# The output matrix loaded and split inside the attention block instead of at the start of the output block

## What was changed

The load of the output matrix and its split move into the attention block. The loads go over buffers that are no longer read there; GpSimd does all eight casts and subtractions. The buffers of the split matrix (`wo`, `wo_raw`, `whi`, `wlo`) are placed from the base of the attention block's memory, and `WO_AT` says at which place each row block lies. The second buffer of value pages moves, the fourth pair's values go into the buffer of the key pages, and the new keys are copied to `knew` first. The attention halves of token tiles 0 and 1 are split by ScalarE and VectorE in the loop over pairs, at k = 2. In the output block the row blocks are taken in natural order, attention first, so TensorE waits for a tile's convolution half only at the fifth.

```diff
@@ -103,6 +103,7 @@
...
+WO_AT = (2, 3, 6, 7, 0, 1, 4, 5)
...
@@ -134,8 +135,15 @@
         m["page_rep"] = sb_in(whole, "page_rep", [P, 2 * NB], I32)
         m["neghalf"] = sb_in(whole, "neghalf", [P, 1])
 
+        F32R = mybir.dt.float32r
+        with ExitStack() as product:
+            m["whi"] = sb_in(product, "whi", [P, 2, D], F32R)
+            m["wlo"] = sb_in(product, "wlo", [P, 2, D], F32R)
+            m["wo"] = sb_in(product, "wo", [P, KC, 2, D], F32R)
+        with ExitStack() as product:
+            m["vpage1"] = sb_in(product, "vpage1", [P, 2, RUN * P])
+            m["wo_raw"] = sb_in(product, "wo_raw", [P, KC, 2, D])[:, :, 1, :]
         with ExitStack() as qkv:
-            F32R = mybir.dt.float32r
             with ExitStack() as indexer:
 
@@ -1247,12 +1256,12 @@
     lnv = sb_in(st, "lnv", [P, 2, RT])
     rwide = sb_in(st, "rwide", [P, GRP * P])
     spread = sb_in(st, "spread", [P, 3, P])
+    knew = sb_in(st, "knew", [P, NB * NT])
 
     LNJ = 4 * NH + 1
     LNB = NBLK // 2
     sq = mask[:, MK_OFF[LNB]:MK_OFF[LNB] + 2 * CC * 384].bitcast(F32).rearrange("p (c t) -> p c t", c=CC)
-    vpage1 = up[:].rearrange("p g x -> p (g x)")[:, 0:2 * RUN * P].rearrange("p (b n) -> p b n", b=2)
-    vpage = [vpage0, vpage1]
+    vpage = [vpage0, m["vpage1"], vpage0, kpage]
 
     prob = kpT[:].rearrange("p s n -> p (s n)").rearrange("p (s n) -> p s n", n=SEQ)
@@ -1301,6 +1310,11 @@
     s_nm = sem("a_nm")
     s_y = sem("a_y")
     s_done = sem("a_done")
+    s_wo = [sem(f"a_wo{i}") for i in range(2)]
+    s_oh = sem("a_oh")
+    s_ol = m["s_ol"] = sem("a_ol")
+    s_ah = m["s_ah"] = sem("a_ah")
+    s_al = m["s_al"] = sem("a_al")
 
 
     heads = [(i, g, kv) for i in reversed(range(NBLK)) for g in range(GRP) for kv in range(NKV)]
@@ -1346,6 +1360,29 @@
             for b in range(NB):
                 sp.dma_start(vnew[:, b, :], v[b * NT:(b + 1) * NT, RT - 1, :]).then_inc(s_vn, 16)
 
+            wo_rows = a["w_out"].rearrange("(k p) n -> k p n", p=P)
+
+            def load_out(q, s):
+                sp.dma_start(wo_raw[:, WO_AT[q], :], wo_rows[q]).then_inc(s, 16)
+
+            load_out(0, s_wo[0])
+            load_out(1, s_wo[0])
+            sp.wait_ge(s_s, NHD)
+            load_out(2, s_wo[1])
+            load_out(3, s_wo[1])
+            sp.wait_ge(s_oh, 2)
+            sp.wait_ge(s_m, NHD)
+            sp.wait_ge(s_var, len(TCH))
+            sp.wait_ge(s_o, NHD // NKV)
+            sp.wait_ge(s_vn, 16 * NB)
+            sp.wait_ge(s_z, 2)
+            sp.wait_ge(s_bq, NKV)
+            for q in range(4, 7):
+                load_out(q, s_wo[0])
+            sp.wait_ge(s_oh, 4)
+            sp.wait_ge(s_ss, NPAIR)
+            load_out(7, s_wo[1])
+
         @block.gpsimd
         def _(pool):
             def load(cache, dst, b, s):
+            def split_out(q, s, n):
+
+                pool.wait_ge(s, n)
+                nc.gpsimd.tensor_copy(wo[:, WO_AT[q], 0, :], wo_raw[:, WO_AT[q], :]).then_inc(s_oh, 1)
+                pool.wait_ge(s_oh, q + 1)
+                nc.gpsimd.tensor_tensor(wo[:, WO_AT[q], 1, :], wo_raw[:, WO_AT[q], :], wo[:, WO_AT[q], 0, :],
+                                        ALU.subtract).then_inc(s_ol, 1)
+
             nc.gpsimd.memset(bq[:], 0.0).then_inc(s_z, 1)
+            nc.gpsimd.tensor_copy(knew[:], kT[:, SEQ:T]).then_inc(s_z, 1)
             for b in range(2):
                 load(a["cache_k"], kpage[:, b, :], b, s_kp[b])
-            for b in range(4):
-                if b == 2:
-                    pool.wait_ge(s_ow, 16 * 4 * PH)
-                load(a["cache_v"], vpage[b // 2][:, b % 2, :], b, s_vp[b // 2])
+            for b in range(2):
+                load(a["cache_v"], vpage[0][:, b, :], b, s_vp[0])
             for b in range(2):
                 pool.wait_ge(s_kp[b], 16)
-                pool.wait_ge(s_vp[b], 32)
-            pool.wait_ge(s_z, 1)
+            pool.wait_ge(s_vp[0], 32)
+            pool.wait_ge(s_z, 2)
 
             def inverse_sigma(n):
                 pool.wait_ge(s_ve, n + 1)
@@ -1397,6 +1441,10 @@
                 if r >= 6:
                     pool.wait_ge(s_rs, r - 5)
                 split_query(r)
+                if r < 4:
+                    pool.wait_ge(s_ql, NKV * (r + 1))
+                    split_out(r - 2, s_wo[0], 32)
+                    pool.wait_ge(s_ol, r - 1)
                 if r >= 5:
                     pool.wait_ge(s_ql, NKV * (r + 1))
                     inverse_sigma(r - 5)
@@ -1407,14 +1455,25 @@
                     load(a["cache_k"], kpage[:, b % 2, :], b, s_kp[b % 2])
 
 
+            def load_values(pr):
+                for b in (2 * pr, 2 * pr + 1):
+                    load(a["cache_v"], vpage[pr][:, b % 2, :], b, s_vp[pr % 2])
+
             load_keys(1)
-            for k in range(NPAIR):
-                if 1 <= k < NPAIR - 1:
-                    pool.wait_ge(s_so, k)
-                    for b in (2 * k + 2, 2 * k + 3):
-                        load(a["cache_v"], vpage[(k + 1) % 2][:, b % 2, :], b, s_vp[(k + 1) % 2])
-                if k + 2 < NPAIR:
-                    load_keys(k + 2)
+            pool.wait_ge(s_bq, NKV)
+            load_values(1)
+            load_keys(2)
+            split_out(2, s_wo[1], 32)
+            split_out(3, s_wo[1], 32)
+            pool.wait_ge(s_so, 1)
+            load_values(2)
+            load_keys(3)
+            split_out(4, s_wo[0], 80)
+            split_out(5, s_wo[0], 80)
+            pool.wait_ge(s_kt, NB * NPG // 4)
+            load_values(3)
+            split_out(6, s_wo[0], 80)
+            split_out(7, s_wo[1], 48)
 
         @block.scalar
         def _(act):
@@ -1495,7 +1554,16 @@
             exponentials(0)
             for e in range(PT + 2, 2 * PT):
                 take_pages(e)
+            def attn_high(i):
+                act.wait_ge(s_am, NBLK)
+                act.wait_ge(s_so, 2)
+                nc.scalar.copy(whi[:, 0, i * CC * P:(i + 1) * CC * P].rearrange("p (c t) -> p c t", c=CC),
+                               moT[:, 0:CC, i * P:(i + 1) * P]).then_inc(s_ah, 1)
+
             for k in range(NPAIR):
+                if k == 2:
+                    attn_high(0)
+                    attn_high(1)
                 if k + 1 < NPAIR:
                     exponentials(k + 1)
                 if k + 2 < NPAIR:
@@ -1624,12 +1692,14 @@
                 pe.wait_ge(s_ke, PT * (pr + 1))
                 if pr >= 1:
                     pe.wait_ge(s_sp, pr)
+                else:
+                    pe.wait_ge(s_z, 2)
                 for c, (s, n) in enumerate(key_chunks(KEYS)):
                     nc.tensor.matmul(bank[c][:, 0:n], repb[:, pr, :], maskS[:, s:s + n], start=True, stop=False,
                                      skip_group_check=True)
                     for b2 in range(2):
                         b = 2 * pr + b2
-                        keys = kpT[:, b2, s:s + n] if s < PAST else kT[:, SEQ + b * NT:SEQ + (b + 1) * NT]
+                        keys = kpT[:, b2, s:s + n] if s < PAST else knew[:, b * NT:(b + 1) * NT]
                         last = nc.tensor.matmul(bank[c][b2 * HD:(b2 + 1) * HD, 0:n],
                                                 bq[:, b, :, :, :].rearrange("p k g t -> p (k g t)"), keys,
                                                 start=False, stop=True, skip_group_check=True)
@@ -1656,7 +1726,7 @@
                 for j in range(NPG + 1):
                     w = P if j < NPG else NT
                     for b2 in range(2):
-                        vals = vpage[pr % 2][:, b2, j * P:(j + 1) * P] if j < NPG else vnew[:, 2 * pr + b2, :]
+                        vals = vpage[pr][:, b2, j * P:(j + 1) * P] if j < NPG else vnew[:, 2 * pr + b2, :]
                         last = nc.tensor.matmul(bank[7][b2 * HD:(b2 + 1) * HD, 0:P],
                                                 probST[0:w, j, b2 * HD:(b2 + 1) * HD], vals,
                                                 start=(j == 0), stop=(j == NPG))
@@ -1785,6 +1855,13 @@
                     y = conv[:, c, t0:t0 + w]
                     nc.vector.tensor_tensor(y, y, gate[:, q % CC, 0:w], ALU.mult).then_inc(s_done, 1)
 
+            def attn_low(i):
+                dve.wait_ge(s_ah, i + 1)
+                nc.vector.tensor_tensor(wlo[:, 0, i * CC * P:(i + 1) * CC * P].rearrange("p (c t) -> p c t", c=CC),
+                                        moT[:, 0:CC, i * P:(i + 1) * P],
+                                        whi[:, 0, i * CC * P:(i + 1) * CC * P].rearrange("p (c t) -> p c t", c=CC),
+                                        ALU.subtract).then_inc(s_al, 1)
+
             def maximum(k):
                 dve.wait_ge(s_ss, k + 1)
                 nc.vector.tensor_reduce(sm[:, 0, k:k + 1], ps[:, 0:5, :].rearrange("p b n -> p (b n)")[:, 0:KEYS],
@@ -1804,6 +1881,9 @@
                     nc.vector.tensor_copy(probST[0:w, 4 * q:4 * q + nj, :],
```

(66 more changed lines are left out.)

## The computation

```python
def prompt_attention(q, k, v, qi, wi, ki, topk):
    ...
        idx, valid = index_topk(qib, wib, ki, pos, topk)
        return sparse_attend(qb, gather_rows(k, idx), gather_rows(v, idx), valid)
...
def sample_attention(q, k, v, qi, wi, ki, pool_k, pool_v, pool_ik, page_table, topk):
    ...
    k_past = pool_k.reshape(-1, N_KV_HEADS, HEAD_DIM)[phys]
    v_past = pool_v.reshape(-1, N_KV_HEADS, HEAD_DIM)[phys]
    ...
    return sparse_attend(q, k_sel, v_sel, valid)
...
def mix_and_mlp(x, attn_o, conv_o, w_out, g_mix_post, g_mlp_pre, w_up, w_down, g_mlp_post):
    m = jnp.einsum('bte,ed->btd', jnp.concatenate([attn_o, conv_o], axis=-1), w_out)
    x = x + rmsnorm(m, g_mix_post)
    h = rmsnorm(x, g_mlp_pre)
    f = jnp.einsum('btf,fd->btd', jnp.square(jax.nn.relu(jnp.einsum('btd,df->btf', h, w_up))), w_down)
    return x + rmsnorm(f, g_mlp_post)
```

## Where the time went without the edit

| what | us |
|---|---|
| median of 3 executions | 1678.25 |
| lowest, highest | 1670.65, 1679.81 |
| the profiled execution's own time | 1670.35 |
| its span | 1668.6 |
| TensorE matmuls busy in the span | 1536.3 |
| VectorE / ScalarE / GpSimd busy | 705.1 / 612.4 / 417.9 |
| mean granted TensorE clock | 0.967 of full speed |

### Its profile

How to read it: one execution, slowest core, us unless ns; L and a number is a source line. 1 busy time by engine, 2 the same in 40 slices (tenths; PEclk the granted TensorE clock), 3 DMA queues, 4 the chain that set the end, 5 groups by cost and what they waited for, 6 DMA issues and landing times.

```text
span 1668.6 us, 22157 instructions
## 1 busy us (share of the span) xinstructions
PE 1536.3 (92%) x8544; PEld 1278.9 (77%) x8544; DVE 705.1 (42%) x1322; ACT 612.4 (37%) x1092; POOL 417.9 (25%) x432
## 2 busy tenths in 40 slices
PE   3798888998979999885999999999999999999995
PEld 2356625663468877454879999999999999999995
DVE  1234916777976544246454222222222222222224
ACT  3112725888325765474433112121212212030211
POOL 2132100112594221104332212121212121212124
PEclk9999998999989998997999999999999999999998
DMA  6011104143007000337001111111111111111112
GB/s 208 19 37 24 49 11 119 60 68 67 7 3 224 36 2 1 119 134 246 0 1 51 44 46 47 43 42 46 49 39 50 38 50 38 50 38 50 39 45 101
DMA packets 92884, 97.66 MB, mean 59 GB/s; under 512 B 14822, under 2 KB 80438, under 8 KB 90500
## 3 DMA queue, kind: packets, MB, share of 16 engines
q1 hardware_dynamic: 89324, 75.71, 15.5%
q0 software_dynamic: 3488, 20.98, 3.4%
HBM read 85.55 MB, written 11.45 MB: 58 GB/s over the span
## 4 chain that ended last, share of the span: by engine, by line
PE 51%; DVE 1%; POOL 1%; DMA 1%; issue 0%; ACT 0%; SPq 0%; DVEq 0%; POOLq 0%; ACTq 0%
PE ps L2185 17%; PE ps L2187 17%; PE ps L2186 17%; PE ps L2219 0%; POOL y L2069 0%; DVE wo L2291 0%; DVE y L2366 0%; DMA wo_raw<-in_w_out 0%; DMA out_y_p<-y 0%; POOL wlo L2030 0%; PE ps L2271 0%; DVE xlo L2282 0%; DVE wlo L2287 0%; DVE y L2376 0%; SPq L1979 0%
## 5 line engine op out<-in xcount | busy, mean ns | idle before, releaser
L2030 POOL TENSOR_TENSOR wlo<-wraw,whi 128x1024 fp32r<-128x1024 f32 x62 | 149.0, 2403 | 573.1 <-ACT whi L2083 573.1
L2186 PE MATMUL ps<-xlo,whi 128*128 128x384 f32 (+1 forms) x768 | 250.3, 326 | 0.0
L2185 PE MATMUL ps<-hhi,whi 128*128 128x384 f32 (+1 forms) x720 | 235.1, 327 | 0.8 <-POOL wlo L2030 0.8
L2187 PE MATMUL ps<-hhi,wlo 128*128 128x384 f32 (+1 forms) x720 | 235.2, 327 | 0.0
L2186 PE MATMUL ps<-hlo,whi 128*128 128x384 f32 (+1 forms) x720 | 234.9, 326 | 0.0
L2083 ACT CAST whi<-wraw 128x1024 fp32r<-128x1024 f32 x62 | 65.2, 1052 | 296.5 <-PE ps L2187 293.8
L2343 DVE TENSOR_TENSOR rel<-rel 128x384 f32<-128x384 f32 (+1 forms) x96 | 51.5, 537 | 283.6 <-ACT rel L2160 283.6
L2186 PEld LDWEIGHTS ps<-xlo,whi 128*128 128x128 f32 x768 | 144.2, 188 | 0.0
L2160 ACT ACTIVATE rel<-ps 128x384 f32<-128x384 f32 (+1 forms) x96 | 45.3, 473 | 264.3 <-PE ps L2187 264.3
L2185 PEld LDWEIGHTS ps<-hhi,whi 128*128 128x128 f32 x720 | 135.2, 188 | 1.1 <-POOL wlo L2030 1.1
L2187 PEld LDWEIGHTS ps<-hhi,wlo 128*128 128x128 f32 x720 | 135.2, 188 | 0.0
(11 more groups left out here) (304 smaller groups left out, 2860.8 us busy)
## 6 DMA issues: line engine op xcount, KB each, us to landing
wraw<-in_w_up SPq DMA_DIRECT2D x32, 512.0 KB, 4.0
wraw<-in_w_down SPq DMA_DIRECT2D x32, 512.0 KB, 3.4
x<-in_x SPq DMA_DIRECT2D x16, 512.0 KB, 10.0
w<-in_w_rows SPq DMA_DIRECT2D x2, 2048.0 KB, 11.3
w<-in_w_u SPq DMA_DIRECT2D x2, 2048.0 KB, 10.5
wo_raw<-in_w_out SPq DMA_DIRECT2D x8, 512.0 KB, 6.2
out_y_p<-y SPq DMA_DIRECT2D x8, 512.0 KB, 2.6
up<-by_channel SPq DMA_DIRECT2D x32, 86.0 KB, 4.0
```

Of the source, the lines that this page charges most:

```text
L2030: nc.gpsimd.tensor_tensor(wlo_of(j, last), raw[:], whi_of(j, last), ALU.subtract).then_inc(s_wlo, 1)
L2185: nc.tensor.matmul(o, wh, xh, start=first, stop=False)
L2186: nc.tensor.matmul(o, wh, xl, start=False, stop=False)
L2187: return nc.tensor.matmul(o, wl, xh, start=False, stop=last)
```

## Forecast, written ahead of the run

The prediction took TensorE to bound the output stage, except at its start, where it waits for the output matrix's load and split. Its terms, -18 + 3 + 3 = -12 us from 1678.25 and a little more for scatter, gave 1664 us, range 1653 to 1673.

## Timing with the edit

Faster: a run takes 1.1% less time than it did.

| | before | after |
|---|---|---|
| median | 1678.07 us (7 executions) | 1657.09 us (7 executions) |
| lowest to highest | 1670.65 to 1679.81 | 1653.13 to 1664.50 |
| profiled execution, its span | 1670.35, 1668.6 | 1657.09, 1655.3 |
| last attention write starts | 751.81 | 750.41 |
| first output product starts | 764.37 | 751.36 |

The ratio of after to before is 0.9891, with a 95% interval from 0.9863 to 0.9918: 18 us less, 14 to 23. The traces differ by 13.3 us and the medians by 21. An execution of either kernel falls into one of two groups some 8 us apart, by what TensorE's clock does inside the attention block. The trace of before is of the quick group and the median of before is of the other, so this text compares stretches of traces, or group with group.

A forecast was written before the change was run, and what follows sets the result against it.

The forecast's parts named there:

- load and split are what holds TensorE at the start of the output block: Start of output block: without load and split there, the first half tile ends at 759 to 763, gaining 16 to 20 us.
- the wait for the gain row: Before tile 2 in the output block: gain load ends near 777, tile 1 near 775, about 3 us lost.
- the eight splits on GpSimd and the two attention splits: Attention block: six of GpSimd's eight splits fall in the sample pairs; with two attention splits there, 3 us lost.
- The 1.2 to 3.4 us range: Attention block: GpSimd's subtraction also stretches VectorE's operations, 1.2 to 3.4 us for one form.
- The cast, estimated at 1.3 us: Each GpSimd split inside attention: about 1.3 us for its cast, an estimate from 64x512 query casts of 0.65.
- 3.5 MB more traffic: Attention block: pages of keys and values still come ahead of use, though 3.5 MB more flow there.
- The sum in the stretch: Output start, gain row wait and sample pairs together: -18 + 3 + 3 = -12 us from 1678.25.
- The predicted time of 1664 us: Whole kernel: -12 us from 1678.25 and a little more for scatter, range 1653 to 1673; faster by over 0.5% at 0.82.

## Review

### Why the prediction was right, and which terms were off

The main cause: TensorE no longer waits for the output matrix at the start of the output block. Before, the first product came 12.6 us behind the last attention write, and the first half tile (24 products) was then starved piece by piece and mostly at half clock, so that its last product started 27.5 us behind that write. After, the first product comes 1 us behind it and the last product of the half tile starts 7.9 us behind it. Of that, a new wait, for the row of gains that scales the output, takes 8 us back. Measured from the last attention write to the first output store, the kernel before took 873.5 and 873.8 us in two traces, the changed one 861.7 and 860.9: 12.4 us less. The difference is complete at the end of the fifth token tile (11.86 us in the first pair of traces) and the same at the store (11.87), so nothing behind that tile has a part in it.

How it divides was shown by moving one part at a time. With the matrix loaded in the attention block but split in the output block, that stretch took 866.6 us. So the early load (with the natural order of row blocks and the early attention halves, which were kept and not tested by themselves) brought 7 us. The early split brought 5 us more, and 11 us in kernels where the gain row was issued earlier, 855.3 us against 866.3.

Point by point:

- The prediction said that load and split are what holds TensorE at the start of the output block, and that taking them out brings 16 to 20 us, 18 in its sum. Right, and slightly too small: the last product of the first half tile moved by 27.5 - 7.9 = 19.6 us against the last attention write (27.2 - 6.3 = 20.9 in a second pair of traces).
- It said that the wait for the gain row gives back about 3 us before tile 2. The mechanism was right and the size was not. The row came at 778.04 us, near the 777 it had, but it left out that the scaled row and the split on VectorE stand behind it, 1.9 us until the product. TensorE stood 4.97 us there in one trace and 6.03 in another, and the clock was low behind it: the first 15 products started 0.43 us apart instead of 0.23, 3 us more. With the gain row issued 11.3 us behind the last attention write instead of 22.5, the wait fell to 1.5 us, the slow products went away, and the stretch fell by 6.4 us (7.3 in a second pair of traces). This term should have been 8, not 3. The prediction timed the wait and forgot the clock behind it, although it had reckoned with half clock at the start of the output block.
- It said that the eight splits on GpSimd and the two attention splits cost 3 us in the sample pairs. This step failed: they cost nothing. A pair took 18.65 us before and after. GpSimd was busy 32.1 us instead of 9.5 in the attention block's last 91 us, but hardly anything that it could hold up ran beside it. VectorE's maxima (2.30 us) and the two attention splits fell into GpSimd's gaps; beside the splits VectorE mostly copied from PSUM, and these copies kept their 0.69 us. The 1.2 to 3.4 us range that the prediction took as its warning belongs to VectorE subtracting two SBUF operands while GpSimd does the same. By the Trainium skill, SBUF — State Buffer, section "SBUF: two separate sides", VectorE and GpSimd share a pair of ports as an exclusive lock, which a VectorE operation with two SBUF inputs needs against a GpSimd operation that reads SBUF. The trace agrees: VectorE's 128x1024 subtraction took 1.21 us alone and 2.54 to 3.40 beside GpSimd's. The warning was not empty either: in the prompt heads one operation of VectorE that scales a tile in SBUF took 2.58 us beside a split instead of 0.78, in both traces of the changed kernel. It had slack, and the heads kept their pace. The cast, estimated at 1.3 us, took 1.04 to 1.42.
- It said that 3.5 MB more traffic wouldn't delay the pages. Right (the eight row blocks are 4 MB, and 3 MB of it was issued behind 665 us): from 670 to 685 us the DMA engines were busy 0.88 instead of 0.38, and TensorE waited for no page.
- The sum in the stretch: 19.6 gained, 8 given back, 11.6 left, near the 11.9 of this pair of traces and the 12.4 of both, and near the -12 that the prediction had. That closeness is luck: two terms were off, +5 and -3, and nearly cancelled, with the first term too small by 1.6.
- The predicted time of 1664 us is 7 above the measured median of 1657.09, within the range. The stretch that the prediction summed up lost 12 us; most of the rest is a matter of which executions the medians fell on. In some executions of every version TensorE runs at half clock for up to 27 us late in the prompt heads, worth 5 to 8 us. Of 53 executions of the kernel before, 8 lay in the quick group (below 1672 us), and of 13 of the changed one, 7 did (below 1658). Like with like, the changed kernel is about 14 us faster in both groups (means of 1669.1 to 1655.4, and 1677.5 to 1663.6), 1 to 2 us more than in the stretch, and no run says where these lie.

What stays open is whether the change shifts the share of quick executions. With the splits on GpSimd in the attention block it was 10 of 22, counting the kernel with the gain row early. In all kernels without them it was 12 of 73. That is more than chance would readily give, though the groups were drawn after the times were seen; and the two splits that come before the slow stretch end at 564.4 us, 90 us ahead of it, and no run isolated a mechanism. If the share does shift, the change is worth more than 14 us on average.

### What to carry to other kernels

When a wait at the door of a stage goes, look for the next transfer that was timed by it: here the gain row was issued behind a weight block's split, which was early enough only as long as TensorE was late. Price an idle gap together with the clock behind it; here a gap of 5 us cost 8, and one of 1.5 us in the middle of dense products cost nothing more. And before charging GpSimd work to VectorE, see what VectorE does in the same microseconds and whether anyone waits for it: its copies from PSUM didn't feel the splits, and the one operation that took three times as long had slack. Where executions fall into groups, compare stretches of traces ahead of medians; a median of four executions hid a gain of 6 us here.

### What the runs showed of the hardware that was not expected

The clock fell while TensorE was busy. In both traces of the kernel before, it falls behind a short wait (1.15 us) followed by 24 matmuls of one column each, the sums of squares. All eight traces of this study have that wait, those matmuls and the fall behind them. Then the clock returns after about 3 us in the one and after 27 us in the other, where TensorE was busy without a gap until 672 us. The windows of the second (span us, busy us of TensorE, its weight loads, VectorE, ScalarE and GpSimd, granted clock, DMA share, GB/s):

```profile
650.00:652.00 2.00, 2.00 (x25) 1.99 (x25) 0.00 (x0) 0.74 (x3) 0.00 (x0) 1.00 0.00 0
652.00:654.00 2.00, 2.00 (x13) 1.20 (x10) 0.89 (x5) 0.47 (x2) 0.18 (x1) 0.54 0.00 0
...
670.00:672.00 2.00, 2.00 (x11) 1.11 (x9) 1.01 (x6) 1.32 (x7) 0.00 (x0) 0.50 0.00 0
672.00:674.00 2.00, 1.50 (x10) 0.78 (x9) 0.21 (x1) 0.64 (x3) 0.00 (x0) 0.50 0.00 0
674.00:676.00 2.00, 1.40 (x8) 0.71 (x4) 0.00 (x0) 0.56 (x1) 0.00 (x0) 0.50 0.00 0
676.00:678.00 2.00, 1.92 (x8) 1.58 (x9) 1.18 (x3) 0.61 (x2) 0.00 (x0) 0.50 0.00 0
678.00:680.00 2.00, 1.91 (x10) 1.61 (x10) 0.00 (x0) 1.35 (x3) 0.00 (x0) 0.63 0.00 0
680.00:682.00 2.00, 1.81 (x13) 1.19 (x13) 0.00 (x0) 1.65 (x4) 1.03 (x1) 1.00 0.24 49
```

The stretch above differs: heads with matmuls of 128 to 256 columns kept TensorE busy in every microsecond from 654 to 672 at a granted clock of 0.50, and it came back only at 679, behind windows with gaps. The measurement decides; why one execution recovers after 3 us and another only after 27 stays open. Open too is the start of the output block: behind 0.98 us of idle, eight products ran 0.43 us apart in one trace of the changed kernel and none in the other.
